# Four reorderings and a norm applied behind the up projection, in a two-block transformer kernel on one core

## The diff under test

Five places change. In the retention, the fifth unit of a head is cut in three: two chunks go ahead of the value transposes, four between these and the products with the values, two behind them. TensorE's wait for the conditioning vector's copy out of PSUM moves from the end of each of the three merges to a later point (behind three units of the differential attention, behind the first half of the convolution's units, behind the output projection). At the end of the second block's feed-forward part for the latents, VectorE copies the transposed rows of one unit earlier, ahead of the eviction. Before the last feed-forward part, VectorE writes a token tile's diagonal between the token sums. And the first block's second norm is no longer applied to the up projection's input: the input is x times the norm's weight, split while the output projection still runs, and the reciprocal root of each token, spread over the partitions, multiplies the ReLU of each up result as it leaves PSUM; the square follows on ScalarE. The first of the four feed-forward rounds is written out ahead of the loop on TensorE, which had three rounds in a loop.

```diff
                 unit(u + 3, HH, HL, G1)
+                unit(u + 4, HH, HL, GM, part=(0, 2))
                 for s in range(2):
...
-                unit(u + 4, HH, HL, GM)
+                unit(u + 4, HH, HL, GM, part=(2, 6))
                 pe.wait_ge(r_v, val(Count(1, (h, 1))))
...
                 last.then_inc(r_pv, 1)
+                unit(u + 4, HH, HL, GM, part=(6, KC))
                 unit(u + 5, HH, HL, GM)
...
+            def merged(r):
+
                 pe.wait_ge(ada_out, ADA_GROUP[r] + 2 + 1)
...
                 unit(Count(U_DIFF + k), HH, HL, G1 if k else GM)
+            merged(0)
...
+                if h == 0:
+                    merged(1)
                 ada_step(Count(ADA_GROUP_CONV + h), h, True)
...
                 unit(Count(U_OUT + n), MH, ML, GS, ready=(m_lo, 0))
-            token_sums_added(ssq, sqb)
-            token_rows(0)
-
-
-            def ff_up(part, final):
+            merged(2)
+
+
+            def ff_up(part, final, rooted=True):
                 for n in range(KC):
-                    unit(count(U_FF + n, (part, 16)), HH, HL, GM, ready=(ap_lo, KC))
+                    if n == 0 and not rooted:
+                        unit(Count(U_FF), HH, HL, GM, part=(0, 5), ready=(ap_lo, KC))
+                        token_sums_added(ssq, sqb)
+                        unit(Count(U_FF), HH, HL, GM, part=(5, KC), ready=(ap_lo, KC))
+                        token_rows(0)
+                    else:
+                        unit(count(U_FF + n, (part, 16)), HH, HL, GM, ready=(ap_lo, KC))
...
-            with pe.Fori(0, FF1 // D - 1) as part:
+            ff_up(0, False, rooted=False)
+            ff_down(0, False)
+            with pe.Fori(1, FF1 // D - 1) as part:
...
                 token_square(n, X[:, n, META:T1], sqb, SEQ)
+                act.activation(HH[:, n, META:T1], X[:, n, META:T1], ACT.Copy,
+                               scale=col_a[:, 8 + n:9 + n]).then_inc(ap_hi, 1)
+            nap[0] += KC
             token_root()
-            for c in range(KC):
-                hi_part(HH[:, c, META:T1], tmp[c % 2][:, 0:SEQ])
...
-                        done(u)
-                        act.activation(sqb[0][:, 0:SEQ], acc(G[u.slot], GM), ACT.Relu).then_inc(ff_r, 1)
                         split(u + 2)
                         act.wait_ge(evicted[u.slot], val(u.turns() + 2))
+                        act.activation(sqb[1][:, 0:SEQ], sqb[0][:, 0:SEQ], ACT.Square)
+                        act.drain()
...
                 token_add(ssq[:, 0:SEQ], sqb, n)
+                dve.wait_ge(ap_hi, nap[0] + n + 1)
+                dve.scalar_tensor_tensor(out=HL[:, n, META:T1], in0=X[:, n, META:T1], scalar=col_a[:, 8 + n:9 + n],
+                                         in1=HH[:, n, META:T1].bitcast(F32), op0=ALU.mult,
+                                         op1=ALU.subtract).then_inc(ap_lo, 1)
+            nap[0] += KC
+            dve.sem_inc(ap_tmp, KC)
             token_rooted()
-            scaled(KC, lambda c: tmp[c % 2][:, 0:SEQ], lambda c: HH[:, c, META:T1], lambda c: HL[:, c, META:T1],
-                   lambda c, b: dve.scalar_tensor_tensor(out=b, in0=X[:, c, META:T1], scalar=col_a[:, 8 + c:9 + c],
-                                                         in1=ROW[0], op0=ALU.mult, op1=ALU.mult))
+            dve.tensor_copy(tmp[0][:, 0:SEQ], ROW[0])
...
-                    dve.drain()
-                    dve.wait_ge(ff_r, val(count(1 + n, (part, 8))))
-                    dve.scalar_tensor_tensor(out=sqb[1][:, 0:SEQ], in0=acc(G[u.slot], GM), scalar=0.0,
-                                             in1=sqb[0][:, 0:SEQ], op0=ALU.max,
+                    done(u)
+                    dve.scalar_tensor_tensor(out=sqb[0][:, 0:SEQ], in0=acc(G[u.slot], GM), scalar=0.0,
+                                             in1=tmp[0][:, 0:SEQ], op0=ALU.max,
                                              op1=ALU.mult).then_inc(evicted[u.slot], 1)
...
                 for n in range(KC):
+                    if rows is not None and n >= 1:
+                        rows(n - 1)
                     down(Count(base + 60 + n), n, final and n >= 6)
                     token_add(ss2[:, 0:SEQ], tm2, n)
-                    if rows is not None and n >= 2:
-                        rows(n - 2)
-                if rows is not None:
-                    rows(KC - 2)
...
                                          op0=ALU.mult, op1=ALU.add).then_inc(x2r, 1)
-            for t in range(NT):
-                if t == NT - 1:
-                    split(Count(U_OUT2 + 1 + KC))
-                z_diag(1, t)
+                if t >= 2:
+                    z_diag(1, t - 2)
+            z_diag(1, NT - 2)
+            split(Count(U_OUT2 + 1 + KC))
+            z_diag(1, NT - 1)
```

More of the change, by code:

```diff
@@ L507, in build @@
         m_lo = sem("merged_ready")
-        ff_r = sem("ff_relu"); ff_hi = sem("ff_hi"); ff_lo = sem("ff_lo")
+        ff_hi = sem("ff_hi"); ff_lo = sem("ff_lo")
         ada_landed = [sem(f"ada_landed{s}") for s in range(2)]
```

## The computation

```python
def rms_norm(x, w):
    xf = x.astype(jnp.float32)
    y = xf * lax.rsqrt(jnp.mean(xf * xf, axis=-1, keepdims=True) + EPS)
    return (y * w.astype(jnp.float32)).astype(x.dtype)
...
    merged = (g[:, :, 0] * (ret @ w_branch[0]) + g[:, :, 1] * (diff @ w_branch[1])
              + g[:, :, 2] * (conv @ w_branch[2]))
    x = x + merged @ w_out

    u = jnp.square(jax.nn.relu(rms_norm(x, norm2_w) @ w_up))
    return x + u @ w_down
```

## The kernel as it stood

| what | value |
|---|---|
| time, median of 3 runs | 2864.53 us (2862.29 to 2867.96) |
| the profiled execution: time / span | 2864.75 us / 2863.0 us |
| mean granted TensorE clock, share of full speed | 0.992 |
| TensorE products busy | 2787.0 us, 97% |
| VectorE busy | 1494.7 us, 52% |
| ScalarE busy | 1152.4 us, 40% |
| share of the last chain: TensorE / issue / VectorE / ScalarE | 75% / 19% / 2% / 2% |
| TensorE idle until the retention's normed rows (4 heads, VectorE) | 2.4 us |
| TensorE idle until the second block's diagonal at 2467.25 us (VectorE) | 6.6 us, once |
| the four token sums on VectorE before that diagonal | 4.87 us together |

### One profiled run, no edit

The page is one execution under the profiler, slowest core; times in us unless marked ns, Lnnn a source line. Parts: engine busy times, 40 slices in busy tenths (PEclk is TensorE's granted clock), DMA queues, the critical chain, the costliest instruction groups (busy, mean ns, idle before and its releaser), DMA issues.

```text
span 2863.0 us, 42824 instructions
## 1 busy us (share of the span) xinstructions
PE 2787.0 (97%) x14982; PEld 2305.1 (81%) x14982; DVE 1494.7 (52%) x2366; ACT 1152.4 (40%) x1787; POOL 36.9 (1%) x28
## 2 busy tenths in 40 slices
PE   8999999899999999999999999999999999899998
PEld 6888888779987788879998888787777778788887
DVE  3335455555664665667764375365455554433334
ACT  4323465432222332246653242355654543422223
POOL 0000000000000000000000000000000000000000
PEclk9999999999999999999999999999999999999999
DMA  4224222243443455536653333332211123233332
GB/s 118 73 66 132 82 59 59 86 128 114 121 141 110 124 150 168 167 111 172 180 158 108 96 88 96 89 99 64 57 50 45 40 57 99 68 94 96 95 89 88
DMA packets 504142, 288.84 MB, mean 101 GB/s; under 512 B 17593, under 2 KB 483978, under 8 KB 503898
## 3 DMA queue, kind: packets, MB, share of 16 engines
q1 hardware_dynamic: 504026, 287.33, 34.3%
HBM read 285.20 MB, written 2.10 MB: 100 GB/s over the span
## 4 chain that ended last, share of the span: by engine, by line
PE 75%; issue 19%; DVE 2%; ACT 2%; DVEq 0%; ACTq 0%; DMA 0%; POOL 0%; POOLq 0%
PE unit_acc L815 68%; PE aux L799 2%; PE aux L1408 2%; PE unit_acc L1431 1%; DVE w_lo L2255 1%; PE aux L942 1%; PE aux L1293 1%; PE unit_acc L1313 1%; ACT w_hi L1550 1%; PE aux L1217 0%; PE unit_acc L799 0%; ACT w_hi L1854 0%; DVE tmp L2618 0%; ACT na_v L2063 0%; ACT h_hi L1979 0%
## 5 line engine op out<-in xcount | busy, mean ns | idle before, releaser
L815 PE MATMUL unit_acc<-h_hi,w_hi 128*128 128x512 f32 (+1 forms) x2376 | 824.7, 371 | 8.4 <-DVE h_lo L2324 3.3
L815 PE MATMUL unit_acc<-h_lo,w_hi 128*128 128x512 f32 (+1 forms) x2376 | 805.6, 363 | 0.0
L815 PE MATMUL unit_acc<-h_hi,w_lo 128*128 128x512 f32 (+1 forms) x2376 | 804.9, 363 | 0.0
L2255 DVE TENSOR_TENSOR w_lo<-raw,w_hi 128x1024 fp32r<-128x1024 f32 (+2 forms) x409 | 488.3, 1194 | 447.7 <-ACT w_hi L1550 440.9
L1550 ACT ACTIVATE w_hi<-raw 128x1024 fp32r<-128x1024 f32 (+2 forms) x409 | 423.0, 1034 | 689.4 <-PE unit_acc L815 647.7
L815 PEld LDWEIGHTS unit_acc<-h_hi,w_hi 128*128 128x128 f32 x2376 | 424.3, 189 | 99.7 <-issue 17.9
L815 PEld LDWEIGHTS unit_acc<-h_hi,w_lo 128*128 128x128 f32 x2376 | 424.2, 188 | 75.9
L815 PEld LDWEIGHTS unit_acc<-h_lo,w_hi 128*128 128x128 f32 x2376 | 425.2, 189 | 70.4
L815 PE MATMUL unit_acc<-branch_hi,w_hi 128*128 128x512 f32 x448 | 177.7, 397 | 0.0
L815 PE MATMUL unit_acc<-branch_lo,w_hi 128*128 128x512 f32 x448 | 177.0, 395 | 0.0
L815 PE MATMUL unit_acc<-branch_hi,w_lo 128*128 128x512 f32 x448 | 176.9, 395 | 0.0
(11 more groups left out here) (420 smaller groups left out, 3529.5 us busy)
## 6 DMA issues: line engine op xcount, KB each, us to landing
raw<-in_ffn_w_dram SPq DMA_DIRECT2D x180, 512.0 KB, 3.9
raw<-in_w_in_dram SPq DMA_DIRECT2D x142, 512.0 KB, 3.9
ada_raw<-in_w_ada_dram SPq DMA_DIRECT2D x72, 512.0 KB, 4.7
raw<-in_w_up_dram SPq DMA_DIRECT2D x32, 512.0 KB, 4.1
raw<-in_w_down_dram SPq DMA_DIRECT2D x32, 512.0 KB, 3.9
raw<-in_w_branch_dram SPq DMA_DIRECT2D x24, 512.0 KB, 4.0
raw<-in_ffn_w_dram SPq DMA_DIRECT2D x24, 384.0 KB, 3.4
raw<-in_w_out_dram SPq DMA_DIRECT2D x16, 512.0 KB, 3.8
```

Of the source, the lines that this page charges most:

```text
L815: last = pe.matmul(G[s][0:n, 512 * j:512 * j + m], w[:, k, 0:n], x[:, k, a:a + m], start=(k == 0 and i == 0), stop=(k == kc - 1 and i == 2))
L2255: dve.tensor_tensor(wl[s][:, 0:kc, :], raw[s][:, 0:kc, :], wh[s][:, 0:kc, :].bitcast(F32), ALU.subtract).then_inc(lo_split, 1)
```

## Timing with the edit

The kernel now needs 1.3% less time.

The changed kernel takes 2827.51 us (2826.98 to 2829.09) against 2865.05 us (2862.29 to 2867.96) before: a ratio of 0.987 with a 95% interval of 0.9853 to 0.9887, or 37.5 us less. The forecast was 2840 us, 25 us less, with a range down to 2833 us: right in its direction, too small by a third.

What follows compares the result with a forecast made beforehand. TensorE, busy 97% of the span, was taken to bound the kernel. Savings of 9 (norm) + 4 (conditioning copy) + 5 (retention) + 6 (copied rows) + 1 (diagonal) = 25 us gave 2840 us, range 2833 to 2849.

Steps and rivals of the forecast that it cites:

- The norm: Last output unit to second up unit: chunks split during the output projection cut 17.5 us to 8.2, saving about 9 us.
- The waits for the conditioning vector's copy: At the three merges: 4.1 us of waits go altogether, since units needing nothing of the copy come first; 4 us.
- The retention: Waits of 3.5 us before value transposes and 2.4 us before normed rows, nearly all covered by two 0.7 us chunks each; 5 us.
- The copied rows: TensorE's waits for copied rows, 6.1 us, end because each copy comes a unit earlier; counted as 6 us.
- The diagonal: Before the last feed-forward part: the diagonal comes one token sum earlier, taking 1.2 us off its 6.6 us wait.
- Both have slack: Up units: VectorE's added row copy and ScalarE's square in place of the ReLU fit beneath 5.6 us of products.
- The strongest way to end slower: VectorE's or ScalarE's order, or the written-out round, delays 32 up units 1 us each: 2871 us; chance of slower overall 0.02.
- A wait removed in one place may partly return in the next: Anywhere along TensorE's chain: the reason given for the predicted range of 2833 to 2849 us; no separate size.

## Looking back

### Why the forecast had the direction right and the size too small

The main cause of the 37.5 us: the change takes away stretches in which TensorE, the engine that bounds the kernel, stood still or ran at half clock, and lengthens nothing in return that the runs tie to it. Between the two profiles TensorE's idle time fell by 24.5 us and the busy time of the same 14982 products by 11.2 us. The forecast of 25 us saw the stretches, and priced most of them by the idle time that the row of a wait shows. This is the step that failed: the waits for the conditioning vector's copy, the retention's and those for the copied rows cost 8.4, 7.5 and 7.6 us, not 4, 5 and 6, and a place priced at nothing gave 1.9 us.

- **The norm, forecast 9 us: right, 9.5 us.** This was the one place priced by landmarks, 17.4 us from the end of the output projection to the second up unit, and not by waits. The distance fell to 7.9 us: 5.6 us of unit, 1.7 us of token sums and 0.4 us of row spread (before 1.1) make 7.7, and root and reciprocal run under the unit's last three chunks, as forecast. The waits' rows in this place show 4.8 us, half of the gain, as the first up unit took its 10 us partly at clock 0.50 (to 935.7 us) and partly waiting for chunks. The stretch before, with clock 0.71 in the mean (us; busy us of TensorE's products, its weight loads, VectorE, ScalarE, GpSimd; clock, DMA share, GB/s):

```profile
923.34:940.74 17.40, 12.59 (x44) 8.29 (x45) 12.98 (x19) 6.89 (x11) 0.00 (x0) 0.71 0.21 66
```

- **The waits for the conditioning vector's copy, forecast 4 us: wrong, 8.4 us with them alone moved.** Here the price by rows failed worst. The rows show 4.1 us. What they leave out is the clock: TensorE at 1.2 GHz for up to five us behind a wait of 1.4 or 1.9 us, with a product every 0.43 us instead of every 0.23. Behind the third merge that cost 2.4 us in units that wait for nothing: the output projection took 47.4 us at clock 0.95 and 44.9 to 45.0 us at full clock, with the wait moved away, and also in two profiles (with the retention alone changed, and with the norm alone changed) where the same wait stood and the clock happened to stay full. That it is the idle time that brings the clock down is shown less directly: behind the second and the third merge it fell in 8 of 10 cases with the wait in place, and in none of 6 with the wait moved or filled with useless products. The run with filled waits was profiled once; over eleven runs it was 2.5 us faster by the medians, with an interval from 4.9 us less to 0.3 us more. The Trainium skill, page "TensorE: Matmul & The Clock Gate", Part 1, has the half rate as TensorE's default, which activity lifts; the trace agrees, 0.50 behind the idle stretch and 1.00 behind the filled one.
- **The retention, forecast 5 us: too small, 7.5 us alone.** The waits before the value transposes and before the normed rows went altogether, 5.9 us, where the forecast took off nearly an us. The rest, 1.6 us, is the restart: TensorE's products overlap (one lasts 0.39 us and the next starts 0.23 us after it), a wait ends that overlap, and the products' busy time of the same work fell from 192.5 to 190.9 us when eight waits went. That is 0.2 us for each wait, which no row of waits shows; that the lost overlap is its source is read from the timeline and not tested by itself. The clock has no part in it, at 1.00 before and after.
- **The copied rows, forecast 6 us: too small, 7.6 us alone.** The forecast left out the sixth wait, 1.0 us, and the restarts: idle time fell by 6.6 us, a little less than the 7.1 us of the six rows, and the products' busy time by 1.0 us, again 0.2 us for each wait.
- **The diagonal, forecast 1 us: right.** Its wait went from 6.6 to 5.4 us, one token sum less.
- **"Both have slack", said of VectorE's copy and ScalarE's square in the up units: right, but the new order there is worth something that the forecast had at nothing.** 1.9 us came back in the last up round, where transposes of the second block's context run between the units and wait for VectorE's copies. Before, VectorE could empty a unit only behind ScalarE's ReLU; now it reads the result directly. The fourth group of these transposes, before and after (timeline: start, us, engine, line, operation, idle before):

```profile
1238.73 0.66 PE L799 MATMUL aux<-const,ctx_rows 128*128 128x128 f32 x4 [0.36 <-DVE ctx_x L2640]
```

```profile
1210.50 0.60 PE L799 MATMUL aux<-const,ctx_rows 128*128 128x128 f32 x4
```

- **The strongest way to end slower, a wait of 1 us in each of the 32 up units: did not happen.** From 920 us to the end of the last up round at 1234.4 us TensorE is busy in all of the 314.4 us.
- **"A wait removed in one place may partly return in the next": it did, by chance rather than by cause as far as the runs show.** The latent attention, whose code is as before, took 2.2 us more in the profiled execution, as its 1.9 us wait at the start was followed by a clock of 0.57. The same wait of the kernel before was followed by 1.00 in one profile and by 0.57 in another, and the clock fell there in six of all eight profiles.

The parts do not gain more together than alone: the stages of the four parts that were run alone gave 8.4, 7.5, 11.4 and 7.6 us, with the 0.9 us of the diagonal's stage, which was not run alone, 35.8, and the whole change 35.7 us between the two profiled spans. By the medians of the whole time the four parts gave 7.5, 10.1, 10.4 and 10.8 us, 38.8 together, against 37.5. What is not settled is when a wait brings the clock down. The kernel with the norm alone changed waited the same 1.9 us behind the third merge and kept the full clock. Nor is the idle time all of it: 16 products of one column each stand directly ahead of each of the three waits, so behind the third merge no wide product starts for 4.0 us, and the clock fell 0.3 us into the wait. Such products with no wait behind them brought no fall in any profile, and the wait of the latent attention, which has 384-column products ahead, often did; what each adds was not varied. With all waits in place the kernel before spread over 7 us, from 2861.2 to 2868.3 us, and its mean clock went with it, from 0.994 to 0.991; the changed kernel's four times lie within 2.1 us. So the price of such a wait is an average, and single profiles show it as 0 or as one to two and a half us. The Trainium skill, page "TensorE: Matmul & The Clock Gate", Part 1, says of a kernel's start that the number of slow products varies from run to run of one kernel. The two profiles of the kernel before show such a difference in its middle, the latent attention's start at clock 1.00 in one and 0.57 in the other.

### What to carry to other kernels

Where TensorE bounds the kernel, price a stretch by landmarks (from the last product ahead to the first product at its usual rate behind) and not by the idle time in the row of a wait: here each of the retention's and the copied rows' waits, of 0.6 to 1.2 us, cost 0.2 us more than its row, and one of 1.4 to 1.9 us often one to two and a half us more, in half-clock products behind it. Look at the granted clock in stretches of a few us around each wait before summing up. Work that needs nothing of the awaited result, put in front of the wait, takes idle time, restart and slow products away at once; a norm's per-token factor can be moved behind a product (and behind a ReLU, as it is positive) for this purpose.

### What the runs showed of the hardware

- A wait of TensorE of only 1.4 us, behind 16 products of one column (1.8 us), was followed by some three us at a clock of 0.50 in all five profiles that had it, and one of 0.8 us behind the same products in two of six. The longer one of 1.9 us was followed by it in three of five, so the length of the wait alone does not decide. A wait of 1.9 us behind 384-column products, at the start of the latent attention, was followed by it in six of eight.
- Waits of about one us were followed by it once: in the profile with the three waits moved alone, which keeps the waits for the copied rows and has products of one column directly behind the last of them, the clock was 0.61 and 0.54 in the two stretches of 4 us from 1884 to 1892 us, and that stage took 688.8 us in place of 685.8. The five other profiles with these waits show no fall there.
- A mean granted clock of 0.992 looks like nothing lost; the half-clock stretches behind the second and third merge alone cost about 3.7 us of its 2863 (8.4 us gained where the three waits went, less 4.1 us of idle time and three restarts of 0.2 us).
- Eight useless products in the place of a wait can be faster than waiting: 3.6 us in the two stages concerned of one profile, 2.5 us by the medians of the whole time, where the interval just reaches no change.
